# Picking the token rows of two experts at once, already transposed, in a two-layer MoE decoder step

### Which function is being tuned?

```python
N_EXPERTS, N_GROUPS, E_PER_GROUP, TOP_K, D_FF = 16, 4, 4, 2, 512

def _moe(x, router_w, router_b, w_gate, w_up, w_down):
    t = x.reshape(b * n, d)
    aff = jax.nn.sigmoid((t @ router_w).astype(F32))
    sel = aff + router_b.astype(F32)
    grp_score = lax.top_k(sel.reshape(-1, N_GROUPS, E_PER_GROUP), TOP_K)[0].sum(-1)
    g = jnp.argmax(grp_score, axis=-1)
    in_group = (jnp.arange(N_EXPERTS) // E_PER_GROUP)[None, :] == g[:, None]
    _, idx = lax.top_k(jnp.where(in_group, sel, -jnp.inf), TOP_K)
    gate = jnp.take_along_axis(aff, idx, axis=-1)
    gate = gate / jnp.sum(gate, axis=-1, keepdims=True)
    combine = jnp.sum(jax.nn.one_hot(idx, N_EXPERTS, dtype=F32) * gate[..., None], axis=1)
    out = jnp.zeros_like(t)
    for e in range(N_EXPERTS):
        hdn = jax.nn.silu(t @ w_gate[e]) * (t @ w_up[e])
        out = out + combine[:, e:e + 1] * (hdn @ w_down[e])
    return out.reshape(b, n, d)
```

### What was edited?

The selection matrix becomes the moving side and a 128-column chunk of X the stationary one, so the product comes out transposed and goes to XE in one copy; the turn and its copy are gone. One selection matrix holds the first 64 places of two experts, so the 24 matmuls of 128 columns (8 chunks, 3 token tiles) are done once for a pair: 12 in each of the two experts of the pair before, 10 of them ahead of the turn of the hidden rows and 2 behind it. An expert with more than 64 rows gets its second half by 24 matmuls of 64 columns and one copy. The router's choice is made by counting, for every expert of a group and for every group, how many others beat it, instead of by maxima taken out one after the other (the removed lines are in the kernel above); the first selection is made before the counts are copied.

```diff
+    put("slotbase", np.broadcast_to(np.arange(NE) * 128 + 64 * (np.arange(NE) % 2), (P, NE)))
     put("reversal", np.eye(P)[::-1])
-    put("place", np.broadcast_to(np.arange(128), (P, 128)))
+    put("place", np.broadcast_to(np.arange(1, 129), (P, 128)))
...
-        SEL = QF[:, 0:768].rearrange("p (u t r) -> p u t r", u=2, t=3)
-        XR = QF[:, 1024:1536]
-        XE = QF[:, 2048:3072].rearrange("p (k n) -> p k n", k=KD)
+        SEL = QF[:, 0:384].rearrange("p (t r) -> p t r", t=3)
+        SEL_SECOND = QF[:, 384:576].rearrange("p (t r) -> p t r", t=3)
+        BEATEN = QF[:, 1024:1408].rearrange("p (g e c) -> p g e c", g=12, e=4)
+        GROUP_BEATEN = QF[:, 1408:1504].rearrange("p (t g c) -> p t g c", t=3, g=4)
+        XE = QF[:, 2048:3584].rearrange("p (k n) -> p k n", k=KD)
...
-            def pick_rows(layer, par, places, bank, release=False):
-
-                for t in range(3):
-                    for half in range(2):
-                        ins = pe.matmul(PS[64 * half:64 * half + 64, bank, :], SEL[:, par, t, places:places + 64],
-                                        X[:, t, 512 * half:512 * half + 512],
-                                        start=(t == 0), stop=(t == 2))
-                        if release and t == 0 and half == 0:
-                            ins.then_inc(S(f"experts_used{layer}"), 1)
+            def pick_chunk(bank, sel, w, k, tiles=(0, 1, 2)):
+
+                for t in tiles:
+                    ins = pe.matmul(PS[:, bank, w * (k % 4 if w == 128 else k):w * (k % 4 if w == 128 else k) + w],
+                                    X[:, t, 128 * k:128 * k + 128], sel[:, t, 0:w], start=(t == 0), stop=(t == 2))
                 return ins
 
             def experts(layer):
+                pe.wait_ge(*at(f"sel_ready{layer}", 1))
+                for k in range(KD):
+                    ins = pick_chunk(4 + k // 4, SEL, 128, k)
+                    if k % 4 == 3:
+                        ins.then_inc(S(f"rows_mm{layer}"), 1)
                 pe.wait_ge(*at(f"dispatch_ready{layer}", 1))
                 most = pe.value_load(COUNT[0:1, NE:NE + 1], min_val=0, max_val=TOK)
-                pe.wait_ge(*at(f"sel_ready{layer}", 1))
-                pick_rows(layer, 0, 0, 4).then_inc(S(f"rows_mm{layer}"), 1)
                 with pe.If(most < 129):
...
-                def turn(bank):
-
-                    for k in range(4):
-                        ins = pe.transpose(PS[:, bank, k * 128:k * 128 + 128], XR[:, k * 128:k * 128 + 128], ident)
-                    return ins
-
                 def expert(i, par, e, m):
 
                     p1 = 0 if m == 128 else 64
-                    pe.wait_ge(*at(f"xe_evac{layer}", e + 1))
+                    c0 = 128 if par and m == 64 else 64 if par else 0
                     if m == 128:
-                        rows(par, 64, 4).then_inc(S(f"second_mm{layer}"), 1)
-                        pe.wait_ge(*at(f"second_evac{layer}", e * 2 + 1))
-                        turn(5).then_inc(S(f"second_mm{layer}"), 1)
-                        pe.wait_ge(*at(f"second_evac{layer}", e * 2 + 2))
+                        pe.wait_ge(*at(f"rows_evac{layer}", e + 2 - par))
+                        pe.wait_ge(*at(f"sel_second{layer}", e + 1))
+                        for k in range(KD):
+                            ins = pick_chunk(5, SEL_SECOND, 64, k)
+                        ins.then_inc(S(f"second_mm{layer}"), 1)
+                        pe.wait_ge(*at(f"second_evac{layer}", e + 1))
                     else:
-                        pe.sem_inc(S(f"second_mm{layer}"), 2)
+                        pe.sem_inc(S(f"second_mm{layer}"), 1)
                     wg = slot_of(i, 3 * par).rearrange("p (k n) -> p k n", k=KD)
                     wu = slot_of(i, 3 * par + 1).rearrange("p (k n) -> p k n", k=KD)
                     for k in range(KD):
-                        ins = pe.matmul(PS[0:m, 0, :], XE[:, k, 0:m], wg[:, k, :], start=(k == 0), stop=(k == KD - 1))
+                        if k in (0, 4) and not par:
+                            pe.wait_ge(*at(f"rows_evac{layer}", e + 1 + k // 4))
+                        ins = pe.matmul(PS[0:m, 0, :], XE[:, k, c0:c0 + m], wg[:, k, :],
+                                        start=(k == 0), stop=(k == KD - 1))
                         if k in (0, 4):
                             ins.then_inc(S(f"experts_used{layer}"), 1)
-                        ins = pe.matmul(PS[p1:p1 + m, 1, :], XE[:, k, 0:m], wu[:, k, :],
+                        ins = pe.matmul(PS[p1:p1 + m, 1, :], XE[:, k, c0:c0 + m], wu[:, k, :],
                                         start=(k == 0), stop=(k == KD - 1))
                     ins.then_inc(S(f"sp_gate_up_mm{layer}"), 1)
-                    pe.wait_ge(*at(f"sel_ready{layer}", e + 2))
-                    rows(1 - par, 0, 4, release=True).then_inc(S(f"rows_mm{layer}"), 1)
+                    if not par:
+                        pe.wait_ge(*at(f"sel_ready{layer}", i + 2))
+                    pick = functools.partial(pick_chunk, 4 + par, SEL, 128)
+                    pick(4 * par, (0,)).then_inc(S(f"experts_used{layer}"), 1)
+                    pick(4 * par, (1, 2))
+                    for k in range(1, 3):
+                        pick(4 * par + k)
+                    pick(4 * par + 3, (0,))
                     pe.wait_ge(*at(f"sp_hidden{layer}", e + 1))
                     for k in range(FK):
                         ins = pe.transpose(PS[:, 2, k * 128:k * 128 + 128],
                                            MH[:, 0, :].rearrange("p (f k) -> p k f", k=FK)[:, k, :], ident)
                     ins.then_inc(S(f"sp_ht_mm{layer}"), 1)
-                    pe.wait_ge(*at(f"rows_evac{layer}", e + 2))
-                    turn(5).then_inc(S(f"xe_mm{layer}"), 1)
+                    pick(4 * par + 3, (1, 2)).then_inc(S(f"rows_mm{layer}"), 1)
                     wd = slot_of(i, 3 * par + 2).rearrange("p (k n) -> p k n", k=FK)
...
-                pe.wait_ge(*at(f"rows_evac{layer}", 1))
-                turn(5).then_inc(S(f"xe_mm{layer}"), 1)
...
-                def copy_turned(first, sem):
-
-                    copy(XE[:, :, first:first + 64].rearrange("p (h k) c -> p k h c", h=2),
-                         PS[:, 5, :].rearrange("p (k h c) -> p k h c", k=4, h=2), sem)
+                def copy_rows(h):
+
+                    out = XE[:, 4 * h:4 * h + 4, :].rearrange("p k (u c) -> p k u c", u=3)[:, :, 0::2, :]
+                    copy(out, PS[:, 4 + h, :].rearrange("p (k u c) -> p k u c", k=4, u=2), f"rows_evac{layer}")
 
                 def expert(i, par, e, m):
                     if m == 128:
-                        act.wait_ge(*at(f"second_mm{layer}", e * 2 + 1))
-                        copy(XR, PS[:, 4, :], f"second_evac{layer}")
-                        act.wait_ge(*at(f"second_mm{layer}", e * 2 + 2))
-                        copy_turned(64, f"second_evac{layer}")
+                        act.wait_ge(*at(f"second_mm{layer}", e + 1))
+                        copy(XE[:, :, 64:128], PS[:, 5, :].rearrange("p (k c) -> p k c", k=KD), f"second_evac{layer}")
                     else:
-                        act.sem_inc(S(f"second_evac{layer}"), 2)
+                        act.sem_inc(S(f"second_evac{layer}"), 1)
                     act.wait_ge(*at(f"sp_gate_up_mm{layer}", e + 1))
                     act.activation(MSG[0:m, 0, :], PS[0:m, 0, :], ACT.Sigmoid).then_inc(S(f"sp_sig{layer}"), 1)
-                    act.wait_ge(*at(f"rows_mm{layer}", e + 2))
-                    copy(XR, PS[:, 4, :], f"rows_evac{layer}")
+                    if par:
+                        act.wait_ge(*at(f"rows_mm{layer}", e + 2))
+                        copy_rows(0)
                     act.wait_ge(*at(f"sp_ht_mm{layer}", e + 1))
                     copy(MHT[:, 0, :, 0:m], PS[:, 2, :].rearrange("p (k c) -> p k c", k=FK)[:, :, 0:m],
                          f"sp_ht_evac{layer}")
-                    act.wait_ge(*at(f"xe_mm{layer}", e + 2))
-                    copy_turned(0, f"xe_evac{layer}")
+                    if par:
+                        act.wait_ge(*at(f"rows_mm{layer}", e + 3))
+                        copy_rows(1)
                     act.wait_ge(*at(f"sp_y_mm{layer}", e + 1))
...
+                def beaten(out, values, n):
+
+                    other = values.unsqueeze(2).to_broadcast([P, n, 4, 4])
+                    own = values.unsqueeze(3).to_broadcast([P, n, 4, 4])
+                    earlier = cst("earlier").rearrange("p (e c) -> p e c", e=4).unsqueeze(1).to_broadcast([P, n, 4, 4])
+                    ve.tensor_tensor(out[:, :, :, 0:4], other, own, ALU.is_gt)
+                    link(ve.tensor_tensor(out[:, :, :, 4:8], other, own, ALU.is_equal))
+                    link(ve.tensor_tensor(out[:, :, :, 4:8], out[:, :, :, 4:8], earlier, ALU.mult))
+
+                pairs = G[:, 2:4, :].rearrange("p m n -> p (m n)")[:, 0:72].rearrange("p (g c) -> p g c", g=12)
```

(111 more changed lines are left out.)

### What does the profiler show before the change?

One profiled execution on the slowest core, in us unless ns is written; L12 is line 12 of the kernel. 1 busy time (PEld: TensorE's weight loads), 2 busy tenths in 40 slices (PEclk: granted clock), 3 DMA queues, 4 the chain that ended last, 5 costly groups with the idle time before them and its releaser, 6 DMA issues.

```text
span 1332.3 us, 21693 instructions
## 1 busy us (share of the span) xinstructions
PE 1208.7 (91%) x7359; PEld 607.0 (46%) x7360; DVE 490.7 (37%) x1057; ACT 342.9 (26%) x747; POOL 126.1 (9%) x240
## 2 busy tenths in 40 slices
PE   7999999998969999999899996888879999999885
PEld 3445666665533333333345453655553333333332
DVE  2011656555451011111561787454352111111154
ACT  1102444444011111221123143555211111221211
POOL 1111112110100000000330351000100000000010
PEclk9999999998969999999899997999988999999988
DMA  9964799976539889999755012436745979999741
GB/s 343 418 235 145 281 372 348 381 279 265 196 143 382 336 355 425 426 426 421 254 182 197 28 58 76 118 116 213 291 169 195 396 294 425 428 424 423 304 129 40
DMA packets 95298, 364.33 MB, mean 273 GB/s; under 512 B 15056, under 2 KB 31472, under 8 KB 73472
## 3 DMA queue, kind: packets, MB, share of 16 engines
q1 hardware_dynamic: 75984, 294.19, 56.5%
q0 software_dynamic: 16560, 60.39, 12.7%
q10 hardware_dynamic: 2688, 8.91, 1.7%
HBM read 341.48 MB, written 21.97 MB: 273 GB/s over the span
## 4 chain that ended last, share of the span: by engine, by line
PE 63%; SPq 9%; DVE 5%; DMA 5%; issue 4%; ACT 3%; POOL 0%; DVEq 0%; ACTq 0%; POOLq 0%
PE PS L1042 16%; PE PS L1063 8%; PE PS L986 7%; PE PS L955 5%; PE PS L1257 5%; PE PS L845 4%; SPq L394 4%; DMA ring<-in_moe_w_up 3%; PE PS L1197 3%; PE PS L899 3%; SPq L494 3%; PE PS L858 2%; PE PS L1025 2%; SPq L387 1%; PE PS L1052 1%
## 5 line engine op out<-in xcount | busy, mean ns | idle before, releaser
L1042 PE MATMUL PS<-ring,QKV 128*64 128x512 f32 (+1 forms) x512 | 231.2, 601 | 5.7 <-ACT QKV L1507 3.8
L1045 PE MATMUL PS<-ring,QKV 128*64 128x512 f32 (+1 forms) x512 | 231.2, 601 | 0.0
L1507 ACT ACTIVATE QKV<-PS 128x512 f32<-128x512 f32 (+4 forms) x180 | 94.9, 527 | 361.5 <-PE PS L1063 106.0
L1042 PEld LDWEIGHTS PS<-ring,QKV 128*64 128x64 f32 (+1 forms) x512 | 71.8, 142 | 151.9 <-issue 147.6
L1063 PE MATMUL PS<-ring,QKV 128*64 128x512 f32 (+1 forms) x512 | 123.8, 599 | 0.2
L986 PE MATMUL PS<-X,QKV 128*64 128x512 f32 x432 | 103.7, 616 | 3.1 <-DVE QKV L2252 3.1
L2261 DVE TENSOR_TENSOR QKV<-QKV,PS 64x512 f32<-64x512 f32 (+1 forms) x32 | 21.7, 679 | 216.9 <-ACT QKV L1666 216.9
L2266 DVE COPY QKV<-PS 64x512 f32<-64x512 f32 (+1 forms) x32 | 22.2, 693 | 186.4 <-PE PS L1063 186.4
L756 PE MATMUL PS<-ring,XT 128*128 128x512 f32 (+1 forms) x320 | 87.7, 489 | 0.0
L1507 ACT ACTIVATE KP<-PS 128x512 f32<-128x512 f32 (+1 forms) x114 | 64.5, 579 | 80.9 <-PE PS L845 50.9
L1197 PE MATMUL PS<-ring,XT 128*64 128x256 f32 (+1 forms) x256 | 74.5, 513 | 6.6 <-ACT XT L1507 4.2
(11 more groups left out here) (325 smaller groups left out, 1481.9 us busy)
## 6 DMA issues: line engine op xcount, KB each, us to landing
ring<-in_moe_w_gate SPq DMA_DIRECT2D x64, 1024.0 KB, 11.5
ring<-in_moe_w_up SPq DMA_DIRECT2D x64, 1024.0 KB, 13.7
ring<-in_moe_w_down SPq DMA_DIRECT2D x32, 2048.0 KB, 12.7
ring<-in_cache_a_k SPq DMA_DIRECT2D x64, 512.0 KB, 8.5
ring<-in_cache_a_v POOLq DMA_DIRECT2D x64, 512.0 KB, 8.4
ring<-in_a_w_in SPq DMA_DIRECT2D x10, 1024.0 KB, 18.6
places<-OR POOLq DMA_DIRECT2D x8, 1024.0 KB, 17.0
ring<-in_ple_gate_w SPq DMA_DIRECT2D x8, 1024.0 KB, 14.9
```

The source lines that it names most:

```text
L1042: ins = pe.matmul(PS[0:m, 0, :], XE[:, k, 0:m], wg[:, k, :], start=(k == 0), stop=(k == KD - 1))
L1045: ins = pe.matmul(PS[p1:p1 + m, 1, :], XE[:, k, 0:m], wu[:, k, :], start=(k == 0), stop=(k == KD - 1))
L1507: ins = act.activation(dst, src, ACT.Copy) if scale is None else \
```

### How fast was the old version?

| what | value |
| --- | --- |
| time, median of 3 runs | 1329.42 us (1328.55 to 1330.81) |
| profiled execution, its own time | 1333.99 us, span 1332.3 us |
| PE, DVE, ACT busy in the span | 91%, 37%, 26% |
| HBM read, written | 341.48 MB, 21.97 MB |
| gate and up matmuls (L1042, L1045), busy | 231.2 us each, side by side |
| picking matmuls (L986), busy | 103.7 us, 432 instructions |
| down matmuls (L1063), busy | 123.8 us |
| layer 0, 394 to 410 us: DMA share, GB/s | 0.56, 217 |
| layer 0, 410 to 438 us: DMA share, GB/s | 1.00, 406 |
| layer 0, 438 to 458 us: DMA share, GB/s | 0.89, 341 |
| layer 0, 458 to 480 us: DMA share, GB/s | 0.68, 260 |

### Faster or slower?

Change in run time: +0.63%.

The changed kernel takes 1339.28 us (median of 5 runs, 1336.69 to 1340.23) against 1330.81 us (5 runs, 1328.55 to 1332.36). The ratio is 1.0063, with a 95% interval of 1.0048 to 1.0077: the change costs some 8 us.

The account below looks back on a forecast made before the run. TensorE was taken to bound the expert stage, and behind the crowded expert the weight stream at 425 GB/s. Terms at each layer's start summed to minus 3 us per layer, minus 6 in all: 1323.5 us, between 1315 and 1331.

Parts of the forecast that it names:

- the start of each layer matters: From the first step of the choice to the first gate matmul, 17.1 us; savings there move the end, minus 3 us per layer.
- choice of experts: Start of each layer: pairwise ranks replace about 33 chained steps of 0.22 us by some 19, minus 3 us.
- earlier selection: Start of each layer: making the first selection earlier gives 0.4 us.
- first picking up to the gate matmuls: Start of each layer: 48 instructions, 6.1 us at full clock, up to 12 at half, against 7.3 us; plus 2 us.
- clock back sooner, first gate and up matmuls: Start of each layer: unbroken work brings the clock back before the gate matmuls, minus 1.5 us.
- a tie: Per small expert: 3.23 us of picking and turning removed, 24 instructions of 128 columns added, 3.1 us.
- does not matter much either way: Per small expert: the balance of removed and added TensorE work, 3.23 against 3.1 us, was said to matter little.
- The strongest way to the other side: Short matmuls don't hide weight loads: an expert grows 0.7 us, first picking stays slow, 1336 us; chance of slower 0.11.

### Why was the prediction wrong?

It forecast 1323.5 us (1315 to 1331), 6 us faster; the kernel became 8.5 us slower, 1339.28 us.

**The main cause is a stall on code, which no step of it had.** Its sum, minus 3 us per layer, had terms for the choice, the picking and the clock, and none for the code that the change put into the branch for a crowded expert (one with more than 64 rows). The small experts jump over that branch. In the changed kernel TensorE stands still once in each layer, 4.2 us (404.37 to 408.58) and 5.0 us (from 1036.53), on its way past it, and the first gate matmuls behind the stall run at half clock. The two jumps past it took 5.97 and 5.86 us, where none in the kernel before took over 0.33 us. The first loss is 4.2 us plus 2.6 us (the gate and up matmuls take 9.69 us, 408.58 to 418.27, instead of some 7.1); in layer 1 it is 5.0 plus 1.7 us (8.79 instead of 7.1): 13.5 us in all. With the matmuls for a crowded expert's second half taken out of the long branch into a short one the kernel took 1328.86 us, against 1329.93 us of the kernel before. With code that is never executed put into that branch of the kernel before it took 1337.35 us, with half of that padding 1330.31 us and with twice as much 1356.85 us. So the length of the code that is jumped over is the cause, and neither the picking nor its waits.

**The bridge from these to 8.5 us.** From the last logits of a layer to the first matmul behind its experts the kernel before took 272.2 us in layer 0 (374.41 to 646.58) and 272.5 us in layer 1; the changed kernel 277.0 and 275.5 us. By stretch, changed kernel minus the kernel before:

| stretch | layer 0, us | layer 1, us |
| --- | --- | --- |
| last logits to the first gate matmul | minus 0.6 | minus 1.8 |
| from there to the crowded expert's first gate matmul (three small experts, both stalls) | plus 5.8 | plus 5.5 |
| from there to the first matmul behind the experts | minus 0.3 | minus 0.7 |
| sum | plus 4.9 | plus 3.0 |

So of the 13.5 us lost 7.8 us (4.86 and 2.95) remain, and 5.7 us were covered by what the change saved. With the short branch the same stretches take 270.7 and 271.7 us, 1.5 and 0.8 us less than before, the second with a stop of 1.5 us of its own; that shows some 4 of the 5.7 us, and the rest is not explained. These are single executions: the two profiled ones span 1332.3 and 1337.6 us, only 5.3 us apart, as the rest of the program was 2.5 us shorter in the second, so that 7.8 us lies close to the 8.5 us of the medians is in part luck.

**That the start of each layer matters, from the choice of experts to the first gate and up matmuls: right, with its terms nearly so.** In layer 0:

| term | forecast | measured |
| --- | --- | --- |
| choice of experts | minus 3 us | minus 2.1 us (6.83 to 4.76) |
| earlier selection | minus 0.4 us | minus 0.5 us (3.00 to 2.54) |
| first picking up to the gate matmuls | plus 2 us | plus 1.9 us (7.30 to 9.23) |
| clock back sooner, first gate and up matmuls | minus 1.5 us | minus 1.7 us (8.79 to 7.09) |

Together they make minus 2.4 us where the sum said minus 3. The choice was mis-sized because it was counted in steps of 0.22 us: the comparisons over all experts take up to 0.37 us and the sum over them 0.47 us.

**That picking and turning in the old way and picking in the new would be "a tie" per small expert: close.** The pace went from 14.36 to 13.99 us where weights were at hand. That this "does not matter much either way" held too behind the crowded expert, where the weight stream was said to bound the time: the weights flow at 425 GB/s before and after, and in the changed kernel TensorE waits for weights 4.9 us in each layer, where it waited 1.0 and 0.8 us.

**The crowded expert was left out of the sum.** Its second half took 4.79 us to pick before (438.87 to 443.66) and 6.40 us now (439.38 to 445.78), 1.6 us more, once in each layer, with weights not the limit. Kernel before, then changed kernel:

```profile
438.87 2.60 PE PS L986 x12
...
443.66 1.12 PE PS L1042 x2
```

```profile
439.38 5.52 PE PS L986 x48
...
445.78 1.12 PE PS L1038 x2
```

These 1.6 us, and the choice at minus 2.1 us, are why, as far as the traces show, the change with the short branch is worth only 2.3 us by the stretches above and 1.1 us by the medians (an interval that includes nothing at all), and not 6.

**The strongest way to the other side was the wrong one.** It feared that short matmuls would not hide their loads and take 0.165 us each. They took 0.12 us (20 in 2.43 us). It also counted five experts ahead of the crowded one in each layer; there are three (gate matmuls from 393.83, 409.95 and 424.32 us in the kernel before, and the crowded expert's from 443.66). Its 1336 us lies near the measured time by luck.

**What the stall is made of can be read in the traces; why, only in part.** There are nine such gaps: two in the changed kernel, two in the changed kernel with its loop moved in memory, and one and four in the kernel before with the padding and with twice the padding. Their jumps took 5.6 to 6.2 us; no other jump at that place took over 0.41 us. In all nine the down matmuls hide the first 3.4 to 3.6 us of the jump, a packet on the instruction queue starts within 0.25 us of their end and takes 0.9 to 1.1 us, and the jump ends 1.4 to 1.5 us after the packet. From there TensorE needs 1.7 to 2.7 us more, in which it loads and tests the next expert's count, to the first gate matmul. So the standstill of 4.2 us is 1.0 for the packet, 1.4 behind it and 1.8 for these steps, which in the kernel before were over while the down matmuls still ran. A second packet does not end the wait: in six gaps it starts 0.7 to 1.0 us before TensorE goes on, in three only after.

In the changed kernel no packet is fetched between 440 and 640 us, when the loop has been gone through once; the gaps, too, come only the first time that a jump of the loop is taken. A packet by itself need do no harm: the kernel before fetches three between 385 and 430 us and has no gap there. The Trainium skill ("Runtime: NRT & Kernel Launch", section "Instruction fetch mechanics") says that instructions come in blocks of 16 KiB (256 instructions) fetched ahead in order, and that a taken branch to a block outside the present window of two waits until that block is fetched. The trace agrees in part: the queue's 38 packets move 0.62 MB, some 16 KB each, and a jump over some 230 instructions did no harm while one over some 260 did; but the packet is only 1.0 us of a jump of 6 us. What stays open is why the packet starts only when the down matmuls end, what the 1.4 us behind it are, and why the jump over some 275 stalled in one layer only.

The kernel before has such jumps too. The one at the end of each layer's experts, past the other path of the program (the path for layers in which an expert has more than 128 rows), takes 3.3 us, with a packet from 644.2 us on, and TensorE stands still for 3.5 us (643.07 to 646.58). The change left these jumps nearly as they were (3.5 and 3.3 us). All jumps of that line in the kernel before, shortest, median and longest in ns:

```profile
L998 PEldq COMPARE_BRANCH  x4: 78/1668/3272, 386.6 to 1257.4; - x4
```

### What carries over to other kernels?

A branch that is hardly ever taken can still cost those who jump over it: count the instructions between a jump and its target, and where a change makes that code longer, give the rare part a short branch of its own. In the profile look for idle time of an engine that nothing released ("issue") at a branch, once and on the first pass of a loop, with a packet on the instruction queue beside it, and then for the branch's own record: some 6 us here, where the others took 0.4 us at most. And price such a gap with the slow clock behind it: here 4.4 us of standstill cost 6.6 us.

### What was not expected of the hardware?

The cost of code that is jumped over comes in steps, one gap at a time: in the padded kernel before, some 230 instructions cost nothing, some 275 cost 7.4 us (one gap) and some 370 cost 26.6 us (four). Behind the standstill of 4.2 us the granted clock was 0.50 for 5.2 us; in the kernel before it stayed at 1.00 (438 to 458 us) through the crowded expert's pauses of 0.9 and 0.7 us, and in the changed kernel (480 to 610 us) through waits for weights of up to 1.4 us.
